# Hybrid streaming block on eight cores: projection weights laid out by column group, and the order of the set-up loads

## What was changed

w_in is handed over in another layout: for each of 128 partitions five column groups (q, k, v and two of z; U's is left out), and in a group the partition's eight rows of 512 columns behind each other. `Wb` is laid out alike, group by group. A half of a group is then 2048 consecutive float32 in HBM and 2048 consecutive bf16 in SBUF for each partition: a piece of 8 KB in place of 2 KB (k, v, q) or 4 KB (z). z is loaded as two groups, four DMAs in place of two, with two new semaphores z_in2 and z_in3 that the first transposed z group waits for.

The order changes at six places. POOL asks for k and v after stage_in5 in place of stage_in6, and for q after the root of the first key in place of the third. SP asks for the fourth x tile (`load_x(3)`) after k_in0 in place of k_in1, and no longer waits for v_in1 ahead of wpl, pscale and w_uT (the loads for U). On DVE `norm_k(1)` goes ahead of `scale_h(3)`. On ACT `copy_qT` goes ahead of `expo(b, 3)` in the steps of tiles 5 to 8. The matrices that TensorE multiplies are the same.

The diff:

```diff
--- before.py
+++ after.py
@@ -57,7 +57,7 @@
 
     "c8_in", "rows_in", "consts_in", "wpl_in", "band_in", "bias_in",
     "stage_in0", "stage_in1", "stage_in2", "stage_in3", "stage_in4", "stage_in5", "stage_in6", "stage_in7",
-    "k_in0", "k_in1", "v_in0", "v_in1", "q_in0", "q_in1", "z_in0", "z_in1",
+    "k_in0", "k_in1", "v_in0", "v_in1", "q_in0", "q_in1", "z_in0", "z_in1", "z_in2", "z_in3",
     "late_in0", "late_in1", "late_in2", "late_in3", "late_in4", "late_in5", "late_in6", "late_in7", "late_in8", "late_in9",
     "x_in0", "x_in1", "x_in2", "x_in3", "xr_in0", "xr_in1", "xr_in2", "out_st0", "out_st1", "out_st2", "out_last0", "out_last1",
 
@@ -92,7 +92,7 @@
     w_ada = din("w_ada", [D, 3 * D])
     b_ada = din("b_ada", [1, 3 * D])
     norm_g = din("norm_g", [1, D])
-    w_in = din("w_in", [D, 3 * D])
+    w_in = din("w_in", [128, 5, 8 * 512])
     w_uT = din("w_uT", [512, D])
     w_out = din("w_out", [D, D])
     gq2_d = din("gq2", [128, 1])
@@ -112,7 +112,7 @@
         def sb(name, shape, dt):
             return st.enter_context(nc.sbuf_tensor("sb_" + name, shape, dt))
 
-        Wb = sb("Wb", [128, 8, 3 * D], BF16)
+        Wb = sb("Wb", [128, 6, 8, 512], BF16)
         Wob = sb("Wob", [128, 8, D], BF16)
         biasT = sb("biasT", [128, 3, 1024], F32)
         bcol = sb("bcol", [128, 8], F32)
@@ -325,11 +325,10 @@
             for n in range(8, 16):
                 staged(n, w_ada[(n - 8) * 128:(n - 7) * 128, 0:D])
             load_x(2)
-            sp.wait_ge(S["k_in1"], 16)
+            sp.wait_ge(S["k_in0"], 16)
             load_x(3)
             sp.wait_ge(S["v_in0"], 16)
             load_x(4)
-            sp.wait_ge(S["v_in1"], 16)
             sp.wait_ge(S["chunk_mm"], 7)
             sp.dma_start(out=wst, in_=wpl_d).then_inc(S["wpl_in"], 16)
             sp.dma_start(out=ps_bc, in_=pscale.partition_broadcast(128)).then_inc(S["wpl_in"], 16)
@@ -437,7 +436,7 @@
                 take(b)
                 for kc in range(8):
                     weights(j, n, kc)
-                    m = pe.matmul(bank[b][:, :], lhsT=hT[j % 3][:, kc, :], rhs=Wb[:, kc, n * 512:(n + 1) * 512], start=(kc == 0), stop=(kc == 7))
+                    m = pe.matmul(bank[b][:, :], lhsT=hT[j % 3][:, kc, :], rhs=Wb[:, n, kc, :], start=(kc == 0), stop=(kc == 7))
                 m.then_inc(S[done], 1)
                 held[b] = (reader, count)
 
@@ -445,8 +444,9 @@
                 take(b)
                 for c in range(4):
                     for kc in range(8):
-                        w0 = 2560 + c * 128
-                        m = pe.matmul(bank[b][:, c * 128:(c + 1) * 128], lhsT=Wb[:, kc, w0:w0 + 128], rhs=hT[j % 3][:, kc, :], start=(kc == 0), stop=(kc == 7))
+                        if j == NHALO and c == 0 and kc % 4 == 0:
+                            pe.wait_ge(S["z_in%d" % (2 + kc // 4)], 16)
+                        m = pe.matmul(bank[b][:, c * 128:(c + 1) * 128], lhsT=Wb[:, 5, kc, c * 128:(c + 1) * 128], rhs=hT[j % 3][:, kc, :], start=(kc == 0), stop=(kc == 7))
                 m.then_inc(S["z1_mm"], 1)
                 held[b] = ("z1_set", no(j))
 
@@ -928,7 +928,7 @@
 
             def cast_u(kc):
                 act.wait_ge(S["fold_mm"], kc + 1)
-                act.activation(out=Wb[:, kc, 1536:2048], in_=O[:, kc % 2, :], func=AF.Copy).then_inc(S["u_cast"], 1)
+                act.activation(out=Wb[:, 3, kc, :], in_=O[:, kc % 2, :], func=AF.Copy).then_inc(S["u_cast"], 1)
 
             stats(0)
             stats(1)
@@ -990,13 +990,14 @@
                     tanh_z(b, 0)
                 if s == NHALO + 3:
                     gate_half(0)
+                if not by_dma(a):
+                    copy_qT(a)
                 expo(b, 3)
                 if s == NHALO + 2:
                     tanh_z(b, 1)
                 if s == NHALO + 3:
                     gate_half(1)
                 if not by_dma(a):
-                    copy_qT(a)
                     copy_kT(a)
                 if nxt is not None and not by_dma(nxt):
                     copy_hT(nxt)
@@ -1172,8 +1173,8 @@
             sum_k(0)
             norm_k(0)
             sum_k(1)
+            norm_k(1)
             scale_h(3)
-            norm_k(1)
             shift_h(3)
             sum_k(2)
             norm_k(2)
@@ -1338,24 +1339,25 @@
             pool.memset(mhalf[:], -0.5).then_inc(S["mhalf_set"], 1)
             pool.wait_ge(S["mhalf_set"], 1)
 
-            def load_weights(sems, c0, c1):
+            def load_weights(n, sems):
                 for i, sem in enumerate(sems):
-                    pool.dma_start(out=Wb[:, 4 * i:4 * i + 4, c0:c1], in_=w_in[512 * i:512 * (i + 1), c0:c1].rearrange("(a p) c -> p a c", p=128)).then_inc(S[sem], 16)
+                    pool.dma_start(out=Wb[:, n, 4 * i:4 * i + 4, :].rearrange("p a c -> p (a c)"), in_=w_in[:, n - (n > 3), 2048 * i:2048 * (i + 1)]).then_inc(S[sem], 16)
 
             x_rstd(0)
             x_rstd(1)
-            pool.wait_ge(S["stage_in6"], 16 * 2)
-            load_weights(("k_in0", "k_in1"), 512, 1024)
-            load_weights(("v_in0", "v_in1"), 1024, 1536)
+            pool.wait_ge(S["stage_in5"], 16 * 2)
+            load_weights(1, ("k_in0", "k_in1"))
+            load_weights(2, ("v_in0", "v_in1"))
             x_rstd(2)
             k_rstd(0)
+            load_weights(0, ("q_in0", "q_in1"))
             k_rstd(1)
             x_rstd(3)
             k_rstd(2)
-            load_weights(("q_in0", "q_in1"), 0, 512)
             x_rstd(4)
             k_rstd(3)
-            load_weights(("z_in0", "z_in1"), 2048, 3072)
+            load_weights(4, ("z_in0", "z_in1"))
+            load_weights(5, ("z_in2", "z_in3"))
             k_rstd(NHALO)
             x_rstd(NHALO + 1)
             q_rstd(NHALO)
@@ -1437,7 +1439,7 @@
     ident = np.eye(128, dtype=np.float32).astype(bf)
     common = {
         "w_ada": f(w_ada)[0], "b_ada": f(b_ada).reshape(1, 3 * D), "norm_g": f(norm_g).reshape(1, D),
-        "w_in": f(w_in)[0], "w_out": f(w_out)[0], "gq2": gq2, "gk2": gk2, "biasT": biasT, "wpl": wpl,
+        "w_in": np.ascontiguousarray(np.delete(f(w_in)[0].reshape(8, 128, 6, 512), 3, axis=2).transpose(1, 2, 0, 3).reshape(128, 5, 4096)), "w_out": f(w_out)[0], "gq2": gq2, "gk2": gk2, "biasT": biasT, "wpl": wpl,
         "w_uT": np.ascontiguousarray(f(w_in)[0][:, 1536:2048].T),
         "bcol": np.ascontiguousarray(np.broadcast_to(f(rel_bias)[0][:, 0], (128, 8))),
         "pscale": f(pool_scale).reshape(1, 512), "AcT": AcT, "ApT": ApT, "ident": ident,
```

## What the kernel has to compute

```python
h   = rms_norm(x, norm_g) * (1.0 + scale[:, None, :]) + shift[:, None, :]   # shift, scale, gate = c @ w_ada + b_ada
proj = h @ w_in                                # (B, S, 3072): q 512 | k 512 | v 512 | u 512 | z 1024
q = rms_norm(q per head, q_norm_g);  k = rms_norm(k per head, k_norm_g)
a_out = chunk_attention(q, k, v, rel_bias)     # own chunk of 64 and 8 left chunks, bias, softmax
p_out = multiscale_pool(u, w_pool, pool_scale) # trailing means of 2, 4, 8, 16 minus the token, linear per group
y = concatenate([a_out, p_out], -1) * silu(z)
x = x + gate[:, None, :] * (y @ w_out)
```

## Baseline

| what | value |
|---|---|
| time, median of 3 runs | 692.61 us (692.35 to 694.12) |
| the profiled execution's own time | 695.05 us |
| its span on the slowest core (core 6) | 693.5 us |
| spans of cores 0 to 7 | 681.7, 688.5, 681.0, 688.9, 691.5, 686.9, 693.5, 687.5 us |
| TensorE busy on core 6 | 642.6 us, 93% of the span |
| DVE, ACT, POOL busy | 470.3, 378.4, 235.8 us |
| share of the chain that ended last: TensorE, DMA, DVE | 78%, 11%, 4% |
| of it, DMAs from w_in into `Wb` | 7% |

### Profiler output for the unedited kernel

One profiled execution on the slowest core, in us unless ns is written; L12 is line 12 of the kernel. 1 busy time (PEld: TensorE's weight loads), 2 busy tenths in 40 slices (PEclk: granted clock), 3 DMA queues, 4 the chain that ended last, 5 costly groups with the idle time before them and its releaser, 6 DMA issues.

```text
span 693.5 us, 17534 instructions; the slowest of 8 cores (681.0 to 693.5 us)
## 1 busy us (share of the span) xinstructions
PE 642.6 (93%) x5976; PEld 351.4 (51%) x5976; DVE 470.3 (68%) x626; ACT 378.4 (55%) x665; POOL 235.8 (34%) x260
## 2 busy tenths in 40 slices
PE   5866887988889999999999999999999999999996
PEld 2332554544445555555555555555555555555553
DVE  4444236688466777777777777777777777777765
ACT  0223555666356656666666666566666666666552
POOL 3124324445344333333333333333333333333320
PEclk9987999999899999999999999999999999999999
DMA  8987998062543354545455555554545445333433
GB/s 244 304 138 193 267 242 253 2 237 69 168 126 100 105 127 127 128 130 131 127 128 129 131 130 130 131 130 130 131 130 131 130 130 131 100 97 96 101 84 129
DMA packets 97949, 97.92 MB, mean 141 GB/s; under 512 B 75332, under 2 KB 78916, under 8 KB 97736
## 3 DMA queue, kind: packets, MB, share of 16 engines
q1 hardware_dynamic: 89176, 75.32, 41.3%
q0 software_dynamic: 8688, 21.50, 11.1%
HBM read 67.69 MB, written 16.78 MB: 122 GB/s over the span
## 4 chain that ended last, share of the span: by engine, by line
PE 78%; DMA 11%; DVE 4%; issue 3%; ACT 2%; POOL 1%; DVEq 0%; ACTq 0%; POOLq 0%; SPq 0%
PE bank L440 37%; PE bank L566 16%; PE bank L449 8%; DMA sb_Wb<-w_in 7%; PE Sc L519 7%; PE O L542 7%; PE bank L608 2%; DMA sb_shared<-w_ada 2%; DMA sb_xt<-xh 1%; PE bank L486 1%; DVE sb_shared L1086 1%; POOL sb_rq L1305 1%; PE O L625 1%; DVE sb_biasT L1138 1%; PE bank L585 0%
## 5 line engine op out<-in xcount | busy, mean ns | idle before, releaser
L440 PE MATMUL bank<-sb_Wb,sb_hT 128*128 128x512 bf16 x1352 | 316.6, 385 | 20.6 <-DMA sb_Wb<-w_in 10.8
L440 PEld LDWEIGHTS bank<-sb_Wb,sb_hT 128*128 128x128 bf16 x1352 | 125.9, 99 | 164.6 <-issue 31.0
L912 ACT ACTIVATE sb_shared<-sb_shared 128x1024 bf16<-128x1024 f32 x96 | 101.5, 1057 | 114.5 <-DVE sb_shared L1086 113.7
L1086 DVE TENSOR_TENSOR sb_shared<-Sc,sb_biasT 128x1024 f32<-128x1024 f32 x95 | 116.3, 1224 | 27.6 <-PE Sc L519 23.9
L566 PE MATMUL bank<-sb_Wob,sb_late 128*128 128x512 bf16 x496 | 117.3, 380 | 1.1 <-DVE sb_shared L1066 0.7
L909 ACT ACTIVATE sb_shared<-Sc,sb_bcol 128x256 bf16<-128x256 f32 x252 | 98.7, 478 | 14.8 <-PE Sc L519 14.8
L1299 POOL TENSOR_TENSOR sb_rq<-sb_ssq,sb_mhalf 128x8 f32<-128x8 f32 x32 | 78.4, 2451 | 56.9 <-DVE sb_ssq L1029 56.9
L1066 DVE SCALAR_TENSOR_TENSOR sb_shared<-sb_shared,bank 128x512 f32<-128x512 f32 x64 | 44.0, 687 | 77.9 <-ACT sb_shared L889 77.9
L1315 POOL DMA_DIRECT2D out<-sb_xr x31 | 19.2, 619 | 184.4 <-DVE sb_xr L1113 184.4
L1305 POOL TENSOR_TENSOR sb_rq<-sb_ssq,sb_mhalf 128x8 f32<-128x8 f32 x36 | 61.6, 1711 | 24.7 <-DVE sb_ssq L1035 24.7
L542 PE MATMUL O<-sb_Vaug,sb_shared 128*128 128x65 bf16 x1280 | 67.9, 195 | 1.1 <-ACT sb_shared L912 1.1
(11 more groups left out here) (92 smaller groups left out, 591.5 us busy)
## 6 DMA issues: line engine op xcount, KB each, us to landing
sb_xt<-xo SPq DMA_DIRECT2D x32, 512.0 KB, 4.6
sb_xr<-xo SPq DMA_DIRECT2D x32, 512.0 KB, 4.6
out<-sb_xr POOLq DMA_DIRECT2D x31, 512.0 KB, 3.5
sb_shared<-w_ada SPq DMA_DIRECT2D x17, 512.0 KB, 10.4
sb_Wb<-w_in POOLq DMA_DIRECT2D x6, 512.0 KB, 16.3
sb_xt<-xh SPq DMA_DIRECT2D x4, 512.0 KB, 11.7
sb_shared<-w_uT SPq DMA_DIRECT2D x4, 512.0 KB, 9.6
sb_Wob<-w_ada SPq DMA_DIRECT2D x4, 512.0 KB, 29.4
```

The lines of the kernel that those rows point to most:

```text
L440: m = pe.matmul(bank[b][:, :], lhsT=hT[j % 3][:, kc, :], rhs=Wb[:, kc, n * 512:(n + 1) * 512], start=(kc == 0), stop=(kc == 7))
L912: act.activation(out=pT[n % NPT], in_=sbb[(biased(j, u) - 1) % 2], func=AF.Exp).then_inc(S["p_set"], 1)
L1086: dve.tensor_tensor(out=sbb[(n - 1) % 2], in0=S_[:].rearrange("p a b -> p (a b)"), in1=biasT[:, u - 2, :], op=ALU.add).then_inc(S["s_biase ...
```

## On the chip

Faster: a run takes 1.5% less time than it did.

The change took 684.83 us against 693.37 for the kernel before, a ratio of 0.9849 (95% interval 0.9817 to 0.9882); a second timing of the same kernel gave 683.59 us, 0.9843 (0.9818 to 0.9867). Forecast were 677.0 us and a gain of 15.7; the medians lie 8.5 us apart and the ratio gives 10.5, with the time inside the range. The profiled execution took 685.17 us.

The account below looks back on a forecast made before the run. The set-up, with its waits for weights, was taken to bound the kernel. Terms of 9.3 + 5.4 + 3.0 + 2.0 - 1.5 gave 18.2 us on core 6, 15.7 for the slowest core: 677 us, range 670 to 686.

Parts of the forecast that it names:

- The bound: Set-up before the first transposed z group counts one for one; every core needs the same 575 to 577 us afterwards.
- The sum: Gain forecast on core 6, the slowest: 9.3 + 5.4 + 3.0 + 2.0 - 1.5 = 18.2 us.
- Term 1: Set-up to the key of tile 3: it starts at 59.0 against 68.26, 9.3 us earlier (5.5 to 10.9).
- Term 2: Query of the first own tile: wait for w_in and half-clock loss go, 5.4 us, or 3.9.
- Term 3: First transposed z group: its wait for w_in and slow matmuls go, 3.0 us, lower end 1.6.
- the contention: Earlier w_uT, x, bias and gate loads may come later than wanted: 1.5 us lost, between 0 and 6.
- Term 4: Steps after set-up: q's transpose copied ahead of the third exponential saves TensorE waits, 2.0 us, between 0 and 4.2.
- Costs: Extra POOL issues, z waits and new layout cost nothing; contention 1.5 us; w_uT has 3 us margin before the fold.
- SP's queue is starved: SP's loads lose turns to POOL's larger pieces; fold waits 2.2 us for w_uT, 7 us less gain, 684; chance 0.18.
- The slowest core: Another core becomes last; 2.5 us off core 6's gain leaves 15.7 us for the slowest core.
- The pieces do not get faster: 8 KB pieces are cut again, 456 ns instead of 357; the order alone gives 679 us; chance 0.10.
- The pitch rival: w_in's rows 81,920 bytes apart slow its pieces; at 1,000 ns each 699 us, slower than before; chance 0.05.

## Afterwards

### Why the prediction was right or wrong

- **The bound.** Right. z's start varies from 98.8 to 110.4 over the cores, and each needs 573.0 to 574.6 us from there.
- **Core 6.** The sum's 18.2 for 18.6 is partly luck. Up to z's start 14.5 us came, where terms 1 to 3 less the contention gave 16.2; behind it 4.1 came for the 2.0 of term 4. z started in the forecast 98 to 102 on three cores of eight.
- **Term 1.** Right on core 6 (key 3 9.4 us earlier, 9.3 forecast). Over eight cores key 3 moved from a mean of 64.6 to 60.4, 4.2 us. `norm_k` carries about 2 of it; of the request's 1.8 us at most 0.8 was seen. Pieces took 476 ns in place of 357, and values waited 1.5 to 2.4 us for w_in on four cores (0, 1, 5, 7). On core 5 ACT's wait for the first own x tile cost key 3 2.7 us on top.
- **Term 2.** Right: no core waits for q. It was bought twice, though, by early requests and by larger pieces.
- **Term 3.** Right: z's waits are gone, and core 6's transposed group takes 1.95 us, as on core 1 in the earlier trace rows, in place of 2.72.
- **Term 4.** 2.0 forecast, 2.5 measured.
- **Costs.** This step failed on core 1. The margin of 3 us for w_uT was called the thinnest, and the rival "SP's queue is starved" came true there: forecast 2.2 us of wait and 684 us, measured 5.74 us, 2.4 more of half clock, and 684.83. The working took 342 GB/s, the rate of SP's queue alone, and counted the loads ahead of w_uT by their bytes. On core 1 both queues read 231 GB/s in 54 to 64 (twice 0.92 MB, and 0.47 MB): less than the 287 that the rival assumed. SP's turns carried 2 KB rows there, where in the stretch that spoke against the rival both queues had 4 KB. On core 6 no wait came of it. The rival's slip of the x tiles came as well, as ACT's wait.
- **The slowest core.** This step failed too: "with 2.2 us for this and 0.3 for its longer rest the slowest core wins 18.2 - 2.5 = 15.7". The sum was drawn from the core with the largest waits of eight; the mean core had 4.2 us in term 1 and not 9.3, and won 10.0 in all. Even with no wait for w_uT anywhere (q moved back) the time is 681.33. The mean core's 10.0 us, taken off the median of before, give 682.6.
- **The rivals.** "The pieces do not get faster" is more than half true: 476 ns against 521 for four small ones, counted alike. The forecast's 114, 195 and 357 ns counted the records under 512 B as pieces. The pitch rival had its mechanism right, but the change does not have such a pitch. Its numbers take the 3.2 us of the faster pieces twice: from v_in1 at 53.2 with 357 ns, 58.2 is reached at 513 ns and not 612, and 1,000 ns give 73.8 and not 70.6.

Open: why wpl was through at 54.1 on core 6 and at 59.9 on core 1, though both cores had asked for it less than 0.5 us ahead of q. Core 1 waits most for w_uT in both profiles of the change and in the one with the copy moved back (5.74, 3.76, 3.71), but in other executions other cores are last. No run varied what the neighbouring cores load at that time, and none moved wpl and pscale; that is the run to make next.

### What to carry to other kernels

Work out a gain on every core's profile, not on the slowest alone: part of what makes that core the slowest is its own bad draw, and the next core has less to win. A load that is asked for earlier goes ahead of another; name that one, and its margin on the worst core, and count what lies between in turns of the queues as well as in bytes. Two cures for one wait (larger pieces, an earlier request) are to be counted once; here the earlier request was the one not needed.

### What was not expected of the hardware

Queues took turns packet for packet, whatever the sizes (241 packets of up to 8 KB beside 243 of about 2 KB on core 1), so larger pieces raise a queue's share of bytes. With one queue all but alone, four times the piece saved only some 9% of the time (476 ns against 521 for four).
